# Expert bias rows of a mixture-of-experts block: two 4 KB rows spread by GpSimd in place of a spreading DMA

**Profiler page.** How to read it: one execution, slowest core, us unless ns; L and a number is a source line. 1 busy time by engine, 2 the same in 40 slices (tenths; PEclk the granted TensorE clock), 3 DMA queues, 4 the chain that set the end, 5 groups by cost and what they waited for, 6 DMA issues and landing times.

```text
span 2627.4 us, 36853 instructions
## 1 busy us (share of the span) xinstructions
PE 2456.8 (94%) x11506; PEld 1896.9 (72%) x11506; DVE 2214.8 (84%) x2538; ACT 1863.2 (71%) x2318; POOL 245.2 (9%) x427
## 2 busy tenths in 40 slices
PE   2999888889799999999999999999999999999987
PEld 1467755545477788888888888888887888877762
DVE  6634557836789999999999999999999999988966
ACT  2123434632278888889988988888888898888861
POOL 3000030000110000000000000000000000000006
PEclk8999989999799999999999999999999999999998
DMA  7613310031399792925973779101994666999978
GB/s 303 248 59 125 153 57 9 1 136 64 142 396 397 271 370 86 352 87 187 370 276 117 280 260 370 40 32 45 346 397 162 239 239 249 394 395 396 397 284 305
DMA packets 231200, 593.72 MB, mean 226 GB/s; under 512 B 12961, under 2 KB 14285, under 8 KB 227949
## 3 DMA queue, kind: packets, MB, share of 16 engines
q1 hardware_dynamic: 211568, 521.80, 52.9%
q0 software_dynamic: 19584, 71.31, 7.2%
HBM read 536.43 MB, written 56.64 MB: 226 GB/s over the span
## 4 chain that ended last, share of the span: by engine, by line
PE 59%; DMA 9%; DVE 6%; issue 5%; ACT 3%; SPq 2%; POOL 1%; DVEq 0%; ACTq 0%; POOLq 0%
PE PS L998 48%; DMA R<-in_b_gate_up_dram 8%; PE PS L962 4%; PE PS L689 4%; DVE Q L1773 2%; SPq L455 2%; POOL W L682 1%; PE PS L887 1%; ACT Q L1321 1%; PE PS L821 1%; ACT Q L1332 1%; PE PS L941 1%; DVE W L1648 1%; ACT W L1238 0%; ACT W L1259 0%
## 5 line engine op out<-in xcount | busy, mean ns | idle before, releaser
L998 PE MATMUL PS<-Q 128*128 128x512 f32 x4992 | 1202.5, 393 | 3.1 <-DVE Q L1773 1.2
L998 PEld LDWEIGHTS PS<-Q 128*128 128x128 f32 x4992 | 924.8, 188 | 195.6 <-issue 6.0
L1773 DVE TENSOR_TENSOR Q<-W,Q 128x1024 fp32r<-128x1024 f32 x832 | 978.4, 1220 | 42.4 <-ACT Q L1321 37.2
L1321 ACT ACTIVATE Q<-W 128x1024 fp32r<-128x1024 f32 x828 | 832.9, 1049 | 15.9 <-PE PS L998 13.9
L998 PE MATMUL PS<-more_ring,Q 128*128 128x512 f32 x2496 | 601.6, 390 | 10.3 <-DVE Q L1790 10.3
L998 PEld LDWEIGHTS PS<-more_ring,Q 128*128 128x128 f32 x2496 | 467.5, 188 | 112.4 <-DVE more_ring L1773 15.6
L1773 DVE TENSOR_TENSOR more_ring<-W,more_ring 128x1024 fp32r<-128x1024 f32 x416 | 498.3, 1220 | 2.8 <-ACT more_ring L1321 2.3
L1321 ACT ACTIVATE more_ring<-W 128x1024 fp32r<-128x1024 f32 x416 | 432.5, 1055 | 61.8 <-PE PS L998 59.3
L775 PE MATMUL PS<-Q 128*128 128x512 f32 (+1 forms) x768 | 165.3, 378 | 17.4 <-DVE Q L1498 9.7
L775 PEld LDWEIGHTS PS<-Q 128*128 128x128 f32 x768 | 137.9, 200 | 46.1 <-issue 15.1
L689 PE MATMUL PS<-ident,R 128*128 128x128 f32 x960 | 139.3, 281 | 31.0 <-DVE R L1802 10.5
(11 more groups left out here) (252 smaller groups left out, 1887.8 us busy)
## 6 DMA issues: line engine op xcount, KB each, us to landing
W<-in_w_gate_up_dram SPq DMA_DIRECT2D x256, 1024.0 KB, 14.0
W<-in_w_down_dram SPq DMA_DIRECT2D x64, 2048.0 KB, 14.5
R<-in_b_gate_up_dram SPq DMA_DIRECT2D x64, 512.0 KB, 13.2
expert_rows<-R POOLq DMA_DIRECT2D x52, 512.0 KB, 7.0
W<-in_w_ada_dram SPq DMA_DIRECT2D x24, 1024.0 KB, 7.5
expert_rows<-W SPq DMA_DIRECT2D x4, 4096.0 KB, 29.6
W<-in_w_in_dram SPq DMA_DIRECT2D x4, 2048.0 KB, 8.8
W<-in_x_dram SPq DMA_DIRECT2D x3, 2048.0 KB, 12.8
```

Source lines behind the costliest of these rows:

```text
L998: m = pe.matmul(PS[:, 2 * h + a, :], rows[:, k, :], piece[place(s)][:, a * 512:(a + 1) * 512], start=(h == 2 and k == 0 and step == 0), st ...
L1321: a.activation(hi[place(s)], raw[:, s % NS, :], ACT.Copy).then_inc(hi_done, 1 + skip)
L1773: v.tensor_tensor(lo[place(s)], raw[:, s % NS, :], hi[place(s)].bitcast(F32), ALU.subtract).then_inc(lo_done, 1 + skip)
```

**Old kernel.**

| | us |
|---|---|
| median of 3 runs (2627.91 to 2630.02) | 2628.81 |
| the profiled execution's own time | 2629.02 |
| its span | 2627.4 |
| PE busy in the span | 2456.8 (94%) |
| DVE busy | 2214.8 (84%) |
| ACT busy | 1863.2 (71%) |
| POOL busy | 245.2 (9%) |

**Reference program.**

```python
def moe_ffn(h, w_router, b_router, w_gate_up, b_gate_up, w_down, b_down):
    ...
    logits = (xf @ w_router + b_router).astype(jnp.float32)
    top_v, top_i = lax.top_k(logits, TOP_K)
    gates = jax.nn.softmax(top_v, axis=-1)
    ...
    xs = xf[row_tok].reshape(n_blocks, MOE_BLOCK, D)

    def expert_block(args):
        xb, e = args
        gu = xb @ w_gate_up[e] + b_gate_up[e]
        gate, up = jnp.split(gu, 2, axis=-1)
        gate = jnp.minimum(gate, SWIGLU_LIMIT)
        up = jnp.clip(up, -SWIGLU_LIMIT, SWIGLU_LIMIT)
        act = (up + 1.0) * gate * jax.nn.sigmoid(SWIGLU_ALPHA * gate)
        return act @ w_down[e] + b_down[e]

    ys = lax.map(expert_block, (xs, block_expert)).reshape(R, D)
    out = jnp.zeros((T, D), h.dtype).at[row_tok].add(ys * row_gate[:, None].astype(ys.dtype))
    return out.reshape(B, S, D)

def reference(x, c, w_ada, ...):
    ...
        h = rms_norm(x, g_pre_mix[l]) * (1.0 + scale1) + shift1
        y = hybrid_mixer(h, ...)
        x = x + gate1 * rms_norm(y, g_post_mix[l])
        h = rms_norm(x, g_pre_ffn[l]) * (1.0 + scale2) + shift2
        y = moe_ffn(h, w_router[l], b_router[l], w_gate_up[l], b_gate_up[l], w_down[l], b_down[l])
        x = x + gate2 * rms_norm(y, g_post_ffn[l])
    return x
```

**Patch.** The bias of a half is loaded once per expert as one row of 4 KB, half 0 into partition 32 and half 1 into partition 64 (`BR`, columns of `R` that are free in the loop). GpSimd spreads a row to the 128 partitions of `BI[h]` with `partition_broadcast`, twice in every block (also where the expert stays the same), after a wait for ScalarE's copy of the bias before it and, for `h` = 0, for the gather of the next rows. Ahead of each spread it runs a `tensor_tensor` on one element (`settle`). ScalarE waits for the spread (`bi_out`) and no longer for the DMA. SyncE issues the two rows ahead of the expert's first weights. The semaphore `rot_ready` is merged into `pool_const`.

```diff
--- before.py
+++ after.py
@@ -121,6 +121,7 @@
         AB = R[:, 1024:2048].rearrange("p (h n) -> p h n", h=2)
         YS = R[:, 2048:3072]
 
+        BR = [R[32 + 32 * h:33 + 32 * h, 6656:7680] for h in range(2)]
         BI = R[:, 3072:5120].rearrange("p (h a n) -> p h a n", h=2, a=2)
         GS, US = R[:, 5120:5632], R[:, 5632:6144]
         SG = R[:, 6144:6656]
@@ -264,7 +265,6 @@
         gl_in = sem("gl_in")
         gl_ev = sem("gl_ev")
         og_ready = sem("og_ready")
-        rot_ready = sem("rot_ready")
         at_T = sem("at_T")
         at_Tr = sem("at_Tr")
         at_s = sem("at_s")
@@ -316,6 +316,7 @@
         al_done = sem("al_done")
         gu_g = sem("gu_g")
         gu_b = sem("gu_b")
+        bi_out = sem("bi_out")
         gu_c = sem("gu_c")
         gu_r = sem("gu_r")
         gu_sig = sem("gu_sig")
@@ -456,8 +457,7 @@
                                      w_gate_up[0, bass.ds(e, 1), k0 * P:(k0 + 4) * P, c0:c0 + 512].rearrange("a (k p) n -> p (a k) n", p=P)).then_inc(w_piece[g], 16)
 
                 def biases(h):
-                    sp.dma_start(BI[:, h, :, :], b_gate_up[0, bass.ds(e, 1), :].rearrange("o (a h n) -> o h a n", a=2, h=2)[:, h, :, :]
-                                 .broadcast_to([P, 2, 512])).then_inc(bi_in[h], 16)
+                    sp.dma_start(BR[h].rearrange("o (a n) -> o a n", a=2), b_gate_up[0, bass.ds(e, 1), :].rearrange("o (a h n) -> o h a n", a=2, h=2)[:, h, :, :]).then_inc(bi_in[h], 16)
 
                 def down(g):
                     sp.dma_start(raw[:, 16 + 4 * g:20 + 4 * g, :],
@@ -479,12 +479,12 @@
                     for g in range(2):
                         down(g)
                     return
+                for h in range(2):
+                    sp.wait_ge(bi_out, before * 2 + h)
+                    biases(h)
                 for g in range(4):
                     sp.wait_ge(lo_done, before * NS + nth(4 * g + 3))
                     gate_up(g)
-                    if g < 2:
-                        sp.wait_ge(gu_b, before * 2 + g)
-                        biases(g)
                 sp.wait_ge(lo_done, before * NS + nth(19))
                 down(0)
                 sp.wait_ge(lo_done, before * NS + nth(23))
@@ -600,7 +600,7 @@
                 queries_decayed(1, p)
             for h in range(6, QH + KVH):
                 rotary(h)
-            pl.nop().then_inc(rot_ready, 1)
+            pl.nop().then_inc(pool_const, 1)
             for t in range(NT):
                 pl.wait_ge(og_ssq, t + 1)
                 rstd(st[:, 48:52], DV, og_rstd)
@@ -612,12 +612,36 @@
                 rstd(st[:, 24 + t:25 + t], D, x1_rstd)
 
 
+            def settle():
+
+                pl.tensor_tensor(held[0:1, 0:1], mhalf[0:1, 0:1], mhalf[0:1, 1:2], ALU.mult).then_inc(held_done, 1)
+
+            def spread(h):
+                pl.partition_broadcast(BI[:, h, :, :].rearrange("p a n -> p (a n)"), BR[h]).then_inc(bi_out, 1)
+
+            def biases(i):
+                e1 = pl.value_load(EBI[0:1, bass.ds(i + 1, 1)], min_val=1, max_val=NE)
+                for h in range(2):
+                    pl.wait_ge(bi_in[h], e1 * 16)
+                    pl.wait_ge(gu_b, i * 2 + (2 + h))
+                    if h == 0:
+                        pl.wait_ge(xg_in, i * 16 + 32)
+                    pl.wait_ge(held_done, i * 3 + (4 + h))
+                    settle()
+                    spread(h)
+                    pl.wait_ge(bi_out, i * 2 + (4 + h))
+
+            pl.nop().then_inc(bi_out, 1)
+            for h in range(2):
+                pl.wait_ge(bi_in[h], 16)
+                spread(h)
+                pl.wait_ge(bi_out, 2 + h)
             for b in range(2):
                 pl.wait_ge(h2_st[b], 16 * NT // 2)
             pl.wait_ge(ixt_ready, 1)
 
             def gather(n, i=None):
-                pl.wait_ge(held_done, n if i is None else i + n)
+                pl.wait_ge(held_done, n + 1 if i is None else i * 3 + (n + 1))
                 hold()
                 pl.indirect_dma_start(XG, None, h2_dram, bass.IndirectOffsetOnAxis(ap=IX[:, 0:1], axis=0)).then_inc(xg_in, 16)
 
@@ -638,6 +662,8 @@
                 pl.wait_ge(yb_st, i * 16 + (1 - back) * 16)
                 pl.nop().then_inc(ys_free, 1)
 
+            hold()
+            pl.wait_ge(held_done, 1)
             hold()
             pl.nop().then_inc(ys_free, 1)
             pl.tensor_copy(IX[:, :], IXT[:, 0:1]).then_inc(ix_col, 1)
@@ -656,9 +682,20 @@
             link(pl.tensor_tensor(SL[:, :, :].rearrange("p t k -> p (t k)"), SM[:, :, 0], pos[:, :, :].rearrange("p t k -> p (t k)"), ALU.add))
             link(pl.tensor_copy(SLI[:, :], SL[:, :, :].rearrange("p t k -> p (t k)")))
             pl.nop().then_inc(sl_ready, 1)
+            e1 = pl.value_load(EBI[0:1, 1:2], min_val=1, max_val=NE)
+            for h in range(2):
+                pl.wait_ge(bi_in[h], e1 * 16)
+                pl.wait_ge(gu_b, 2 + h)
+                if h == 0:
+                    pl.wait_ge(xg_in, 32)
+                pl.wait_ge(held_done, 4 + h)
+                settle()
+                spread(h)
+                pl.wait_ge(bi_out, 4 + h)
             with pl.Fori(1, last) as i:
                 column(2, i)
                 gather(2, i)
+                biases(i)
                 store(i, 1)
             store(last, 1)
             store(last, 0)
@@ -677,7 +714,7 @@
                     pl.wait_ge(yb_st, total * 16)
 
                     pl.wait_ge(lo_done, total * NS + nth(NS - 1))
-                    pl.wait_ge(held_done, total + 1)
+                    pl.wait_ge(held_done, total * 3)
                     hold()
                 pl.indirect_dma_start(YR[:, j % 16, :], None, y_dram, bass.IndirectOffsetOnAxis(ap=SLI[:, j:j + 1], axis=0)).then_inc(yr_in[j % 16], 16)
             for t in range(NT - 4, NT):
@@ -846,7 +883,7 @@
                     outputs(n, p)
 
             pe.wait_ge(gl_ev, 2 * NT)
-            pe.wait_ge(rot_ready, 1)
+            pe.wait_ge(pool_const, 2)
             for t in range(NT):
                 m = tr(PS[:, t // 4, (t % 4) * P:(t % 4 + 1) * P], AKV[:, t, 0:P])
                 if t % 4 == 3:
@@ -1320,9 +1357,9 @@
                     a.wait_ge(ring_used, nth(s) - RING)
                 a.activation(hi[place(s)], raw[:, s % NS, :], ACT.Copy).then_inc(hi_done, 1 + skip)
 
-            def bias_first(h, e1):
-
-                a.wait_ge(bi_in[h], e1 * 16)
+            def bias_first(h, j):
+
+                a.wait_ge(bi_out, 2 * j + (h + 2))
                 a.activation(PS[:, 2 * h:2 * h + 2, :], BI[:, h, :, :], ACT.Copy).then_inc(gu_b, 1)
 
             def x_high(count, i):
@@ -1337,9 +1374,9 @@
             a.wait_ge(gmt_ps, 1)
             a.activation(GMT[:, :, :].rearrange("p (b t) s -> p b (t s)", b=2), PS[0:NE, 2:4, :], ACT.Copy).then_inc(gu_b, 1)
             a.wait_ge(gmt_ps, 2)
-            bias_first(0, 1)
+            bias_first(0, 0)
             a.wait_ge(gmt_ps, 3)
-            bias_first(1, 1)
+            bias_first(1, 0)
 
             for s in range(AHEAD, 10):
                 high(s, None, 1)
@@ -1363,7 +1400,7 @@
                     high(s, i, e1, 0 if e_next is not None or s < 19 else AHEAD)
                 act_high(0, 6)
                 if e_next is not None:
-                    bias_first(0, e_next)
+                    bias_first(0, i + 1)
                     for s in range(NS, NS + 2):
                         high(s, i, e_next)
                     x_high(i + 2, i)
@@ -1378,7 +1415,7 @@
                     high(s, i, e1)
                 if e_next is not None:
                     a.wait_ge(al_done, i * 2 + 2)
-                    bias_first(1, e_next)
+                    bias_first(1, i + 1)
                     for s in range(NS + AHEAD, NS + 10):
                         high(s, i, e_next)
 
@@ -1687,7 +1724,7 @@
                 n += 2
                 v.wait_ge(dve, n)
                 if t == 0:
-                    v.wait_ge(pool_const, 2)
+                    v.wait_ge(pool_const, 3)
                 if t >= 2:
                     v.wait_ge(tab_ps, t - 1)
                 for k in range(TOPK):
```

**Predicted.** TensorE was taken to bound most blocks at 34.5 us and DMA the new-expert blocks at 37.1 us; 2628.8 - 31 (smaller transfers) + 4 (spreads holding VectorE) = 2602 us, range 2594 to 2690 us.

**After the run.** The kernel now needs 25.2% more time.

| | before | after |
|---|---|---|
| median, us | 2628.36 (2627.39 to 2630.02, 4 runs) | 3290.91 (3281.81 to 3298.43, 4 runs) |
| ratio | | 1.2518 (95% interval 1.2484 to 1.2553) |
| span of the profiled execution, us | 2627.4 | 3280.2 |
| PE busy, us | 2456.8 (94%) | 2641.5 (81%) |
| POOL busy, us | 245.2 (9%) | 525.9 (16%) |

The account below looks back on a forecast made before the run.

Parts of the forecast that it names:

- What bounds the loop: Expert loop: TensorE bounds blocks of a repeated expert at 34.5 us, DMA at 396 GB/s those with a new one at 37.1 us.
- What the smaller transfers are worth: New-expert blocks: 1 MB less DMA each, 2.6 us saved in each of about 12 blocks, 31 us; nothing in the other 40.
- What is added on GpSimd: GpSimd in the loop: 104 spreads of 1 to 3 us each, with half a block's 17 us for one.
- What the spreads take from VectorE: VectorE, with 0.8 us to spare per block: spreads read only one row and hold it little, 4 us taken back.
- The rival that the prediction named: Each of two spreads locks VectorE out for 1.5 us: blocks of 36.7 us, about 2712 us; slower in all had 0.30.

Follow-up runs that it names:

- the kernel with two changes per block: The changed kernel with the one-element tensor_tensor replaced by a tensor_copy ahead of the spreads only, not ahead of the gather: 2767.35 us, ratio 1.0520.

**Why the prediction was wrong.**

The main cause: every time GpSimd went from a `tensor_tensor` to a `partition_broadcast` or back, its queue had a pair of `MODIFY_POOL_CONFIG` and GpSimd stood idle for 5.6 to 11.6 us, 7.2 in the mean. The changed kernel does so four times per block, 206 times in all. With the one-element `tensor_tensor` replaced by a `tensor_copy`, beside which none of these records stood in the loop, and all else kept, the kernel took 2665.8 us in place of 3290.9: 625 of the 662 us lost. The changes alone, added to the kernel before with no engine reading what was added, made it 3025.5 us from 2631.1. That is 394 us and not 625: in the changed kernel GpSimd also waits for the gather to land and ScalarE for the spread bias, so that a configuration change delays more than the store. How the other 231 us divide was not tested.

Point by point:

- *What bounds the loop.* The prediction had blocks of 34.5 us bound by TensorE and blocks of 37.1 us, with a new expert each, bound by the DMA engines. That was right: with the rows loaded and no spreads, the latter fell to 34.6 us with TensorE busy throughout.
- *What the smaller transfers are worth.* It had 31 us. Measured in the loop it was 28.9 us; the kernel without spreads gained 22.6 us (2628.5 to 2605.9), as its loop started 7.1 us later, behind a configuration change of 7.19 us.
- *What is added on GpSimd.* This is the step that failed. The prediction said that GpSimd is nearly idle, put one spread at 1 to 3 us from the rows of other operations, and held that against half a block. The size of the spread was right, 1.3 to 2.4 us. But it priced the new operation and not the passage to it. Nothing in the trace of the kernel before priced it: in its loop there is no configuration change, and the busy share of 9% says nothing about one. In the changed kernel the chain of a block on GpSimd was 42.07 us even with almost no weights in flight, of which 26.8 us were the four gaps, 8 us more than TensorE's block. As that chain holds the gather of the next rows, the bias and the store, TensorE waited for the rows and ScalarE for the bias. While weights flowed it reached 52.6 us, with single changes of up to 11.6 us. From the first bias copy to the last it came to 2435.5 us (722.0 to 3157.5), 47.8 us per block.
- *What the spreads take from VectorE.* This term was mis-sized too. The prediction took back 4 us for it, on the ground that a spread reads only one row; it measured 47 to 49. The rival that the prediction named, a spread that locks VectorE out while it runs, is real and was over-sized. It had 1.5 us for each of two spreads and 2712 us in all. Without configuration changes, full spreads took 47 us more than spreads of 16 columns (2665.8 against 2618.9), 0.9 us per block: VectorE's two-input subtraction of 1.22 us took up to 2.2 us, and VectorE had 0.8 us to spare in a block. This one effect is larger than the whole gain of the transfers, so the change loses 37 us even with no configuration change in the loop; the forecast of a faster kernel would have missed without the main cause as well.

The account of the 662 us: 625 for the configuration changes in the loop, 47 for the width of the spreads, 13 for what 16-column spreads and a configuration change behind the loop cost, less 23 for the smaller transfers (625 + 47 + 13 - 23 = 662). The runs with 16 columns stood beside a kernel before of 2631.1 us and the others beside 2628.5, so the 47 may be 49 and the 13 may be 10. The first is a difference of two whole kernels, so it holds TensorE's lower granted clock too (0.92 over a quiet block, where it was 1.00), where TensorE was busy for 35.1 of 42.1 us; with the configuration changes gone it was 1.00 over the loop again.

A configuration change was not of one length: in the changed kernel it took 5.6 to 6.3 us ahead of a spread and 6.9 to 8.1 us ahead of a `tensor_tensor` in quiet stretches (DMA under 50 GB/s), and up to 11.6 us while weights were in flight. On VectorE, 1.22 us became up to 2.2 us beside a full spread, and with a spread of 16 columns none took more than 1.23 us. As such a spread also writes less, the runs do not separate its reading from its writing.

**What to carry to other kernels.**

Before a new kind of operation goes to GpSimd, ask what runs there between two uses of it: here the chain that alternated between `tensor_tensor` and `partition_broadcast` had a configuration change each way, 7.2 us in the mean, and an engine that was 9% busy before became the slowest one. The page shows it as "issue" time ahead of an operation that waits for nothing, and the view of a single line lists `MODIFY_POOL_CONFIG` in the queue there; the cure tried here was to build the small helper operations from one that ran beside both without a change (`tensor_copy`), which took the kernel from 3291 to 2666 us. And with 0.8 us to spare for VectorE in a block, the width of what GpSimd did beside it counted: two spreads of 1024 columns cost 0.9 us per block, and spreads of 16 columns did not slow VectorE.

**What the runs showed of the hardware.**

- A `tensor_copy` on GpSimd ran behind a `partition_broadcast` and behind a `tensor_tensor` without a configuration change: in the run with copies 196 of them stood among 98 spreads from 760 to 2500 us with no `MODIFY_POOL_CONFIG`, and in the kernel with two changes per block the 51 that ran behind a `tensor_tensor`, with only the gather between, had none (L618). A `tensor_tensor` behind a `partition_broadcast` had one each time, 103 in the changed kernel, and so had the first `tensor_scalar` behind one, twice in the run with copies (gaps of 11.8 and 7.82 us).
- In the changed kernel a configuration change took 5.6 to 6.3 us ahead of a spread and 6.9 to 8.1 us ahead of a `tensor_tensor` while the DMA moved under 50 GB/s. With over 250 GB/s it took 6.0 to 11.6 us. Why it is longer then was not tested.
- A `partition_broadcast` of a row of 1024 float32 to 128 partitions took 1.3 us with VectorE idle (1.30 at 1279.19 us in the changed kernel) and, in the run with copies, mostly 2.3 us beside VectorE's subtractions (median 2282 ns, at least 1298); with 16 columns the median was 293 ns with configuration changes and 289 ns without.
